# Causal convolution of a streaming encoder in 16 phases instead of 4, with the odd blocks reordered

**Profiler page.** How to read it: one execution, slowest core, us unless ns; L and a number is a source line. 1 busy time by engine, 2 the same in 40 slices (tenths; PEclk the granted TensorE clock), 3 DMA queues, 4 the chain that set the end, 5 groups by cost and what they waited for, 6 DMA issues and landing times.

```text
span 4357.1 us, 68932 instructions; the slowest of 8 cores (4330.3 to 4357.1 us)
## 1 busy us (share of the span) xinstructions
PE 4088.0 (94%) x23352; PEld 2259.0 (52%) x23352; DVE 2360.5 (54%) x3684; ACT 1273.0 (29%) x2364; POOL 1006.1 (23%) x1350
## 2 busy tenths in 40 slices
PE   5899999999898999999989999999998999999997
PEld 2445555564544546464645455455555464646464
DVE  2466575876262542727266574757734537272625
ACT  1223232232232323323223232222323233232323
POOL 4231323113122040303032322212221404021212
PEclk9999999999999999999999999999999999999999
DMA  9857776555949576474749556444557554737472
GB/s 242 191 157 143 157 153 142 164 152 150 227 116 202 153 159 195 140 205 130 205 126 179 133 143 140 130 145 142 145 181 184 153 179 138 205 97 217 122 212 85
DMA packets 420074, 701.40 MB, mean 161 GB/s; under 512 B 184786, under 2 KB 273746, under 8 KB 389012
## 3 DMA queue, kind: packets, MB, share of 16 engines
q1 hardware_dynamic: 288276, 538.73, 40.6%
q0 software_dynamic: 131456, 158.26, 21.3%
HBM read 652.85 MB, written 171.64 MB: 189 GB/s over the span
## 4 chain that ended last, share of the span: by engine, by line
PE 73%; DMA 8%; DVE 8%; issue 4%; SPq 3%; ACT 2%; POOL 1%; DVEq 0%; ACTq 0%; POOLq 0%
PE ps L733 44%; PE ps L766 18%; PE ps L904 6%; DMA U<-wc_s 3%; PE ps L781 3%; SPq L1606 1%; DVE U L1346 1%; DVE U L1336 1%; DVE xT L1153 1%; DMA wu_s<-U 1%; DMA xb<-xin 1%; SPq L1615 1%; DMA zd<-concat 1%; DVE stt L1130 1%; DMA rbuf<-w_out 1%
## 5 line engine op out<-in xcount | busy, mean ns | idle before, releaser
L733 PE MATMUL ps<-xT,wbuf 128*128 128x384 bf16 (+5 forms) x14208 | 2533.4, 340 | 86.5 <-DVE U L1182 52.7
L733 PEld LDWEIGHTS ps<-xT,wbuf 128*128 128x128 bf16 x14208 | 1381.4, 98 | 1190.4 <-issue 112.6
L766 PE MATMUL ps<-wout_bf,concat 128*128 128x512 bf16 (+1 forms) x4192 | 920.4, 381 | 28.9 <-DVE concat L1353 18.0
L766 PEld LDWEIGHTS ps<-wout_bf,concat 128*128 128x128 bf16 (+1 forms) x4192 | 410.8, 98 | 532.7 <-issue 47.1
L953 ACT ACTIVATE rbuf<-rbuf,mvt 128x1024 f32<-128x1024 f32 (+1 forms) x131 | 150.4, 1148 | 818.3 <-DVE rbuf L1173 632.5
L1388 POOL DMA_DIRECT2D xb<-xs_a x260 | 139.3, 544 | 1005.9 <-DVE xT L1153 943.9
L1452 POOL TENSOR_TENSOR rbuf<-rbuf,lnb 128x1024 f32<-128x1024 f32 (+1 forms) x131 | 307.8, 2350 | 256.8 <-ACT rbuf L953 237.5
L1292 DVE SCALAR_TENSOR_TENSOR concat<-U,ps 128x384 bf16<-128x384 bf16 (+1 forms) x168 | 94.5, 568 | 492.0 <-PE ps L733 454.4
L1311 DVE SCALAR_TENSOR_TENSOR U<-ps,colp,Bias 128x224 f32<-128x224 f32 (+1 forms) x320 | 116.8, 427 | 438.3 <-PE ps L884 438.3
L904 PE MATMUL ps<-U 128*128 128x224 bf16 (+1 forms) x2880 | 289.4, 264 | 68.1 <-DMA U<-wc_s 63.2
L904 PEld LDWEIGHTS ps<-U 128*128 128x128 bf16 x2880 | 269.8, 102 | 91.2 <-issue 82.0
(11 more groups left out here) (84 smaller groups left out, 2826.2 us busy)
## 6 DMA issues: line engine op xcount, KB each, us to landing
wbuf<-wu_s SPq DMA_DIRECT2D x232, 1024.0 KB, 6.8
U<-wc_s SPq DMA_DIRECT2D x320, 288.0 KB, 6.4
xs_a<-rbuf POOLq DMA_DIRECT2D x65, 512.0 KB, 3.0
wu_s<-w_o POOLq DMA_DIRECT2D x96, 256.0 KB, 12.0
rbuf<-xs_a SPq DMA_DIRECT2D x40, 512.0 KB, 7.1
wc_s<-U SPq DMA_DIRECT2D x64, 288.0 KB, 4.5
rbuf<-xin SPq DMA_DIRECT2D x33, 512.0 KB, 3.8
xb<-xs_a POOLq DMA_DIRECT2D x260, 64.0 KB, 6.5
```

What stands on the lines that cost most here:

```text
L733: i = e.matmul(bank(b)[:, 0:n], lhsT=wbuf[:, slot, kc, c0:c0 + 128], rhs=a, start=kc == 0, stop=kc == 7)
L766: i = e.matmul(bank(b)[0:n, 0:512], lhsT=concat[:, kq, c0:c0 + n], rhs=wout[:, kq, h * 512:(h + 1) * 512], start=kq == first, stop=kq == last)
```

**Starting point.**

| what | value |
|---|---|
| time, median of 3 | 4383.33 us (4364.52 to 4433.65) |
| span of the profiled execution, slowest core | 4357.1 us |
| spans of the 8 cores | 4330.3 to 4357.1 us |
| TensorE busy | 4088.0 us, 94% |
| VectorE / ScalarE / GpSimd busy | 2360.5 / 1273.0 / 1006.1 us |
| DMA packets, under 512 bytes | 420074, 184786 |

**Reference program.**

```python
for layer in range(4):      # x: 4 x 8192 x 1024, each core: 4096 tokens and a halo
    y = pool_conv_layer(...) if layer % 2 == 0 else sgu_conformer_layer(...)
    x = layer_norm(ALPHA * x + y, ln_g[layer], ln_b[layer])

def sgu_conformer_layer(x, ...):
    u, v, gc, a, bglu, gd = split_cols(x @ w_in, [1024] * 6)
    v = layer_norm(v, sgu_ln_g, sgu_ln_b)            # gating units
    sv = einsum('hij,bnjhc->bnihc', ws, v blocks of 128) + sgu_b
    yc = u * sv * silu(gc)
    z = a * sigmoid(bglu)                            # conformer branch
    z = causal_depthwise_conv(z, dconv_w, dconv_b)   # 31 taps
    z = silu(layer_norm(z, dnorm_g, dnorm_b))        # over the 1024 channels
    yd = z * silu(gd)
    return concatenate([yc, yd]) @ w_out
```

**Change tried.** The convolution takes 16 token phases by 8 channels: 3 matmuls of a sixteenth of the block's columns per 8 channels, in place of 9 of a quarter per 32 channels. The DRAM scratch of z has 16 phases, and reads and writes of it and of the result go in rows of a sixteenth of the block. The matrices are not stored whole: a compact table of taps (192 KB for 128 channels) is loaded, and VectorE spreads it to 48 matrices with 8 multiplications by a column of a selector. The convolution's bias moves into the normalisation; one of its two VectorE steps goes to GpSimd, and the small constant goes into the square root's bias. An odd block now begins with all its transposes, mixed with the output products of the block before; z of the first four groups, the value products, the other z groups with the convolution, the gates, and the gating units follow, with the normalising steps under the latter.

```diff
...
+        if k == SEQ.index((1, 0)):
+            self.add("zpad", k)
+        self.add("exp", k, 0)
+        self.tap(k, 2)
+        self.add("exp", k, 1)
+        self.tap(k, 3)
+        for u in range(2):
+            j = self.next_unit()
+            for qq in range(2):
+                self.add("d", k, 2 * u + qq, j)
+                if u == 1:
+                    self.add("zR", k, qq)
+            self.load_unit(j + 3)
+            self.ticks(self.urgent, 4)
+        j0, j1 = self.next_unit(), self.next_unit()
+        l, s = SEQ[k]
+        for idx in range(len(in_subs(l, s))):
+            if in_subs(l, s)[idx][1] == 128:
+                self.add("v", k, idx, j0, j1)
+        self.add("vend", k, j0, j1)
+        self.load_unit(j0 + 3)
+        self.load_unit(j1 + 3)
+        self.ticks(self.urgent, 4)
+        for q in range(2):
             self.add("cv", k, q)
             self.add("czW", k, q)
+            self.add("zR", k, q + 2)
+            self.add("exp", k, q + 2)
+            self.tap(k, q + 4)
+        for u in range(2, 4):
+            j = self.next_unit()
+            for qq in range(2):
+                q = 2 * u + qq - 2
+                self.add("d", k, q + 2, j)
+                self.add("czR", k, q - 2)
+                if q > 2:
+                    self.add("zR", k, q + 1)
+                self.add("cv", k, q)
+                self.add("czW", k, q)
+                self.add("exp", k, q + 2)
+                if q + 4 < 8:
+                    self.tap(k, q + 4)
+            self.load_unit(j + 3)
+            self.ticks(self.urgent, 4)
+        self.add("zR", k, 7)
+        for u in range(2):
+            j = self.next_unit()
+            for c in range(4):
+                self.add("g", k, u, c, j)
+                if u == 0 and c % 2 == 1:
+                    q = 6 + c // 2
+                    self.add("czR", k, q - 2)
+                    self.add("sqr", k, c - 1)
+                    self.add("sqr", k, c)
+                    self.add("cv", k, q)
+                    self.add("czW", k, q)
+                if u == 1 and c % 2 == 1:
+                    self.add("czR", k, 6 + c // 2)
+                if u == 1 and c >= 2:
+                    self.add("sqr", k, c + 2)
+            self.load_unit(j + 3)
+            self.ticks(self.urgent, 4)
         self.preload(k)
+        for u in range(4):
+            j = self.next_unit()
+            for qq in range(2):
+                self.c(k, u, qq, j)
+                n = 2 * u + qq
+                if n == 0:
+                    self.add("sqr", k, 6)
+                    self.add("sqr", k, 7)
+                    self.add("stat", k)
+                    self.add("fin1", k)
+                    self.add("fin2", k)
+                elif n == 1:
+                    self.add("fin3", k)
+                else:
+                    self.add("step", k, 2 * n - 4)
+                    if n < 7:
+                        self.add("step", k, 2 * n - 3)
+        if k + 1 < NK and SEQ[k + 1][0] % 2 == 1:
+            self.tap(k + 1, 0)
+            self.tap(k + 1, 1)
...
+            nt = 0
+            while nt < min(4, ni):
+                self.t_one(k, nt)
+                nt += 1
+            if k == 0:
+                self.add("Wstage", 1)
+                self.load_unit(1)
+                self.load_unit(2)
+            while outs or nt < ni:
+                if outs:
+                    self.out_one(kp, outs.pop(0))
+                if nt < ni:
                     self.t_one(k, nt)
                     nt += 1
...
+        return list(range(6)) + list(range(8, 14)) + [6, 7, 14, 15]
...
-                    for g2 in range(2):
-                        g = gp * 2 + g2
-                        n = base + q * 4 + g
-                        pe.wait_ge(bandw_in[n % 8], bandw_in[n % 8].at(n))
-                        for d in range(9):
-                            i = e.matmul(bank(b)[:, g2 * Bc:(g2 + 1) * Bc], lhsT=wc[n % 8][:, d, :], rhs=zp[q % 2][:, g, 8 - d:8 - d + Bc], start=d == 0, stop=d == 8)
+                    for g8 in range(8):
+                        g = gp * 8 + g8
+                        for d in range(3):
+                            i = e.matmul(bank(b)[:, g8 * Bc:(g8 + 1) * Bc], lhsT=wc[q % 2][:, g * 3 + d, :], rhs=zp[q % 2][:, g, 2 - d:2 - d + Bc], start=d == 0, stop=d == 2)
...
+            elif what == "exp":
+                _, k, q = ev
+                dve.wait_ge(c_rep, c_rep.at("rep"))
+                dve.wait_ge(taps_in[q % 2], taps_in[q % 2].at("tap", k, q))
+                if q >= 2:
+                    dve.wait_ge(mm, mm.at("cv", k, q - 2))
+                for c in range(8):
+                    e.tensor_scalar(out=wc[q % 2][:, :, c * 16:(c + 1) * 16], in0=wtap[:, q % 2, :].rearrange("p (m f) -> p m f", f=16),
+                                    scalar1=rep8[:, c:c + 1], scalar2=None, op0=ALU.mult).then_inc(dv.sem, dv.up("exp", k, q))
...
+                    for f in range(nf):
+                        sl = slice(f * (n // nf), (f + 1) * (n // nf))
+                        o = zv[:, f, 0:h16, :] if part == 2 else zv[:, 2 * part + f, h16:Wz // 16, :]
+                        e.scalar_tensor_tensor(out=o, in0=th[t][:, sl].rearrange("p (b m) -> p b m", m=4), scalar=1.0,
+                                               in1=bank(banks["z", k, q, part])[:, sl].rearrange("p (b m) -> p b m", m=4), op0=ALU.add, op1=ALU.mult).then_inc(dv.sem, dv.up("z", k, q, part))
...
-                    a = dd[q % 2][:, 0:Wo]
                     dve.wait_ge(ac, ac.at("mean", k, 1))
-                    if q >= 2:
-                        dve.wait_ge(ac, ac.at("s1", k, q - 2))
-                    e.tensor_tensor(out=a, in0=concat[:, 8 + q, 0:Wo], in1=ssum[:, 0:Wo], op=ALU.subtract).then_inc(dv.sem, dv.up())
-                    dve.wait_ge(dv, dv.n)
-                    e.tensor_tensor(out=a, in0=a, in1=ssq[:, 0:Wo], op=ALU.mult).then_inc(dv.sem, dv.up("dd", k, q))
-                if 0 <= c - 2 < 8:
-                    q = c - 2
+                    if q >= 3:
+                        dve.wait_ge(ac, ac.at("s1", k, q - 3))
+                    e.scalar_tensor_tensor(out=dd[q % 3][:, 0:Wo], in0=concat[:, 8 + q, 0:Wo], scalar=dbc[:, q:q + 1], in1=ssum[:, 0:Wo], op0=ALU.add, op1=ALU.subtract).then_inc(dv.sem, dv.up("dc", k, q))
...
+            elif what == "step":
+                _, k, c = ev
+                _, Wo, _, _ = odd_dims(*SEQ[k])
+                if c < 8:
+                    a = dd[c % 3][:, 0:Wo]
+                    pool.wait_ge(dv, dv.at("rstd", k))
+                    pool.wait_ge(dv, dv.at("dc", k, c))
+                    e.tensor_tensor(out=a, in0=a, in1=ssq[:, 0:Wo], op=ALU.mult).then_inc(po.sem, po.up("dd", k, c))
...
-                for g in range(4):
-                    n = wc_base(k) + q * 4 + g
-                    if q >= 2:
-                        sp.wait_ge(mm, mm.at("cv", k, q - 2))
-                    sp.wait_ge(band_out[(q * 4 + g) % 2], band_out[(q * 4 + g) % 2].at("band", i_, q * 4 + g))
-                    c = bandw_in[n % 8]
-                    if n >= 8:
-                        sp.wait_ge(c, c.at(n - 8))
-                    e.dma_start(out=wc[n % 8].rearrange("p a b -> p (a b)"), in_=wc_s[i_, q * 4 + g]).then_inc(c.sem, c.up(n))
+                sp.wait_ge(*casted(("wsc", "taps", i_, q)))
+                if q >= 2:
+                    sp.wait_ge(dv, dv.at("exp", k, q - 2))
+                elif SEQ[k][1] > 0:
+                    sp.wait_ge(dv, dv.at("exp", k - 1, q + 6))
+                c = taps_in[q % 2]
+                sp.wait_ge(c, c.n)
+                e.dma_start(out=wtap[:, q % 2, :], in_=wt_s[i_, q]).then_inc(c.sem, c.up("tap", k, q))
...
-                    e.dma_start(out=zd[q, :, :, b0:b0 + Wz // 4], in_=concat[:, 8 + q, 0:Wz].rearrange("p (f b) -> p f b", f=4)).then_inc(c.sem, c.up("z", k, q))
+                e.dma_start(out=zd[q, :, :, b0:b0 + Wz // 16], in_=concat[:, 8 + q, 0:Wz].rearrange("p (f b) -> p f b", f=16)).then_inc(c.sem, c.up("z", k, q))
...
-                for f in range(4):
-                    e.dma_start(out=zp[q % 2][f * 32:(f + 1) * 32, :, p0:Bc + 8],
-                                in_=zd[q, :, f, b0 - 8 + p0:b0 + Bc].rearrange("(g c) b -> c g b", g=4)).then_inc(c.sem, c.up("z", k, q))
+                e.dma_start(out=zp[q % 2][:, :, p0:Bc + 2], in_=zd[q, :, :, b0 - 2 + p0:b0 + Bc].rearrange("(g c) f b -> (c f) g b", g=16)).then_inc(c.sem, c.up("z", k, q))
...
-                    e.dma_start(out=czd[q, :, f, 0:Wo // 4].rearrange("(g c) b -> c g b", g=4), in_=cz[q % 2][f * 32:(f + 1) * 32, :, 0:Wo // 4]).then_inc(c.sem, c.up(k, q))
+                e.dma_start(out=czd[q, 0:128 * Wo].rearrange("(g c f b) -> (c f) g b", g=16, c=8, f=16), in_=cz[q % 2][:, :, 0:Wo // 16]).then_inc(c.sem, c.up(k, q))
...
-                e.dma_start(out=concat[:, 8 + q, 0:Wo].rearrange("p (f b) -> p f b", f=4), in_=czd[q, :, :, 0:Wo // 4]).then_inc(c.sem, c.up("cz", k, q))
```

(109 more changed lines are left out.)

268 lines of the change are left out of this document (77 added, 191 removed).

**Estimate beforehand.** TensorE was taken to bound the kernel: 4383 us less 115 of waits, less 40 for the clock, plus 60 of new DMA waits gave 4288 us, predicted as 4290, range 4130 to 4530 us.

**Effect.** Slower: a run takes 8.1% more time than it did.

The changed kernel takes 4715 us in its best run against 4364 us before; the ratio is 1.081, 95% interval 1.076 to 1.085. (Runs in which one die was held back are left out of every ratio here; with them the medians are 4946 and 4408 us.) The range forecast was 4130 to 4530 us.

The account below looks back on a forecast made before the run.

Parts of the forecast that it names:

- just fits: Odd block's DMA: at the middle price it reaches some 190 us and fits; new waits 6 us a block, 60 in all.
- two prices for a 112-byte piece: Odd block's DMA: 17 ns by bytes or 69 ns by piece, giving 53 to 216 us a block against 71.
- the forecast's 37 for the matrices: Odd block's DMA: 9.4 MB of matrices a block go, about 37 us of engine time.
- The way to the other side: Convolution's stage: if 112-byte pieces cost as much as 448-byte ones, about 4630 us; slower by over 2% had chance 0.27.
- no change: Convolution's matmuls: 3840 for 2880, at 60 to 81 ns for 56 columns 230 to 311 us in sum, as before.
- a higher clock: Odd blocks: granted clock 0.95 costs 11 us a block; fewer stalls give 4 us back, 40 in all.
- VectorE's new work: Odd blocks: 64 spreads a block, 33 us, hidden because VectorE was busy 106 of 241 us.
- The waits for matrices (63 us) and transposes (52 us): Odd blocks: waits of 63.2 and 52.0 us, part of 133 us of which 115 were taken as gone.
- the one for the last outputs: Odd blocks: 18.0 us wait for the last conformer outputs, part of 133 us of which 115 were taken as gone.
- VectorE's spreads of the taps to matrices: Odd blocks: 64 spreads a block at an estimated 0.5 us each, 33 us a block, hidden.
- a forecast gain of 2.2%: Whole kernel: 4383 us to 4288 us; faster by over 2% had chance 0.47, within 2% 0.26.

**Why the prediction was wrong.**

**Main cause.** The kernel became 8.1% slower because the convolution's traffic through DRAM goes in rows of 112 bytes instead of 448 (in the narrower blocks 96 instead of 384), 6,272 rows for 128 channels instead of 2,048. With that traffic in rows of up to 448 bytes, and all else of the change kept, it took 4234 us instead of 4715 (0.974 of the time before). With the old kernel's traffic cut to such small rows, and nothing else changed, it took 4954 us instead of 4354. TensorE waited 454.7 us for the scratch reads in the changed kernel, 100.9 us with the large rows. What in a small row takes the DMA engines' time was not looked into.

**The step that failed: the DMA of an odd block "just fits", so only 6 us a block of new waits.** The forecast took the middle of two prices for a 112-byte piece, so put a block's DMA at some 190 us instead of 164, and held that against the length of the whole block. The addition was of the right order: the hardware queue's packets took 40.6% of 4357.1 us before and 45.7% of 4729.9 us after, 39 us a block more, where 26 were forecast. But the small rows do not spread over the block. Of the 24 transfers of small rows in the block shown (z, its read and the result, for eight groups of channels) 17 are issued in the 123 us in which the convolutions run. There the DMA share was 1.09, while from the value products to the gating units it was 0.78, and TensorE was busy 50 of 123 us. The same stage before the change already stood at 0.90:

```profile
1080.00:1203.00 123.00, 110.55 (x712) 69.36 (x710) 24.09 (x52) 29.14 (x62) 12.88 (x24) 0.93 0.90 230
```

That row of the kernel before (columns: us, busy us of TensorE, weight load, VectorE, ScalarE, GpSimd, then clock, DMA share, GB/s) could have been read before the forecast. Worked out for the stage, with the 32 ns that an extra piece took: 0.90 of 123 us is 111, less the forecast's 37 for the matrices, and 17/24 of 68 us for a block's 33,792 extra rows make some 122 us of transfers in 123, an estimate; 1.09 of 123, 134 us, was measured. New waits of TensorE for DMA were 450 us for the scratch reads (454.7 against 4.4) and 65 us for the value products' weights, which had none: 52 us a block instead of 6.

**The way to the other side was named, with the wrong condition.** The forecast said slower, about 4630 us, if a 112-byte piece costs an engine as much as the 69 ns put down for a 448-byte one. That was not needed: with 69 ns for a large piece and 32 ns for each of the three extra ones, a small piece took about 41 ns, an estimate, and the kernel took 4715 us. So what a full stage costs in waits was put too low on this way too.

**The convolution's matmuls: "no change" was wrong in the kernel's favour.** 60 to 81 ns were put down for 56 columns, from the 81 ns of 128 columns. They took 140.9/3840 = 37 ns, 31 ns with all the traffic in large rows. The busy time fell by 148 us. The Trainium skill, "TensorE: Matmul & The Clock Gate", section "Back-to-back issue gap", gives about 81 ns sustained for 128 columns, which the gating matmul shows here; for fewer columns the sustained line has no figure, and the trace shows that the price goes on falling.

**The clock was given back in the wrong direction.** 40 us were credited for a higher clock. The stage with the waits had a granted clock of 0.71; from the value products of this block to those of the next it was 0.84, against 0.96 before. From 1170 to 1190 us, where TensorE stood idle, it was 0.50, the lower of its two levels, 1.2 GHz. 48 matmuls of the convolution took 2.40 us right after such a wait and 1.42 us at a clock of 1.00. What this cost over the kernel is not shown: the projections' busy time rose from 2533 to 2606 us for the same 14,208 matmuls, but 30 of the 73 us stay with large rows (2564 us), where the clock is back at 0.976.

**What was not in the sum.** VectorE's write of z became strided: 1314 ns for 224 elements a partition, 382 ns for the same count written in order. In order, with the small rows kept, the kernel took 4597 us, about 2.5% less. It is a real second cost; the forecast counted VectorE's new work and not what its write would take.

**What held.** The waits for matrices (63 us) and transposes (52 us) went away, though 65 us for weights took the place of the latter; the one for the last outputs fell from 18.0 to 7.4 us. VectorE's spreads of the taps to matrices took 450 ns each against 500 estimated, and no wait of TensorE is put down to them. With large rows the change is worth 2.6%, beside a forecast gain of 2.2%, but the nearness is luck: there the convolution's matmuls saved 169 us (289.4 against 120.8) that the forecast had at nothing, and 100.9 us were waited for the scratch.

**Rivals.** That the new order leaves too little lead is refuted as the main cause: it is fast with large rows, and the old order is slow with small ones. That the moving of rows to other partitions is at fault is refuted too: the kernel before does it with large rows and waits 4.4 us for the scratch reads, and the old order with small rows is slow without it. That SyncE's single queue is the limit is not borne out: with the result's write issued from ScalarE's queue the kernel took 4678 us, 1.075 (1.059 to 1.091) of the time before against 1.081. The Trainium skill, "DMA: Bandwidth & Descriptors", section "Specifications", gives 512 bytes as the least transfer for line rate; no run here moves this traffic in rows above that bound, both sizes lie below it, and what the runs show is that a quarter of the size, at the same bytes, cost 480 us.

**What to carry to other kernels.**

Weigh a load on DMA in the stage where it falls, not over the block: a share of 0.90 in the stage left no room here, though the block's was 0.68. With rows of 112 and 448 bytes the number of rows counted and not the bytes: the layout with more phases saved 148 us of matmuls and cost 480 us by its rows. Where issues stand for 10 us and more, look at the share of the DMA engines first: at 1.09 a second queue for one of the writes did not help.

**What was not expected of the hardware.**

- An extra piece at the same bytes took 32 ns of a DMA engine on average, 24 to 54 ns for the same write as the engines filled up, and the kernel paid about two thirds of that time. The software queue's packets, the same 131,968 in both, took 20.6% of 4729.9 us beside the small rows and 20.6% of 4232.6 us beside the large ones, 102 us more.
- Matmuls of 48 to 56 columns, each with its own 128x128 weights, followed each other at 31 to 37 ns, where those of 128 columns took 81 ns.
- VectorE's write of bf16 results with a step of 112 bytes took 3.4 times as long as in order (1314 against 382 ns for 224 elements).
